# Stick-breaking units two at a time and rotary partners by transfer in a hybrid attention and expert layer

## What was changed

1. **Rotary partners.** The three matmuls of `swap` go. After the evacuation of chunk k, ScalarE issues four transfers of 32 partitions by 1072 tokens from the chunk in SBUF to a buffer `swapped`, each to the partner's partitions. VectorE multiplies that in place; the partner's sign is put into the sine table once (`facing`). `swapped` is one buffer, so ScalarE waits for the rotation before (`rope_done`) ahead of issuing.
2. **Groups of two units.** `GROUPS` holds 33 groups (one or two units). In a group TensorE makes the values of the group before, the scores of the group after, and then gates, turn, gates, turn, gates, with two quarters in each slot.
3. **Buffers.** VectorE writes the differences back into `keep_b`, and `weigh` of unit n waits for the turn of n-2; `wt` has two buffers; `drain_of` moves to ScalarE.
4. **Start of the stage.** The first gate split moves ahead of the first sticks; two gate quarters move ahead of the scores of units 1 and 2 and the first turn; the table load moves ahead of the last evacuation.
5. **Sample values** by kind of rows, then pair, then half of the columns.
6. **Mixing.** The hi and lo parts of `oa` and `ob` are made in thirds.

```diff
+GROUPS = []
+for _n in range(NUNIT + 1):
+    if _n % UPP < 2 or len(GROUPS[-1]) == 2:
+        GROUPS.append([])
+    GROUPS[-1].append(_n)
+NGROUP = len(GROUPS)
+SLOTS_OF = [[2] * (len(_group) + 1) for _group in GROUPS]
+SLOTS_OF[1][2] = SLOTS_OF[1 + (UPP + 1) // 2][2] = 0
+SLOTS_OF[-1] = [0, 0]
...
-        wgt = [r.take(f"wgt{n}", [P, 2, BW]) for n in range(2)]
         left = [r.take(f"left{n}", [P, 2, BW + 1]) for n in range(2)]
-        wt = r.take("wt", [P, 8 * P])
+        wt = [r.take(f"wt{n}", [P, 8 * P]) for n in range(2)]
...
-            def swap(r):
-                pe.wait_ge(s("u_out"), 3 * (r + 2))
-                for j in range(3):
-                    a, b = TCUT[j], TCUT[j + 1]
-                    if j != 1:
-                        pe.wait_ge(s("rope_sin"), 3 * r + (j + 1 if j == 0 else 2))
-                    pe.matmul(ps[:, rope_bank(r, j), 0:b - a], rot, U[:, ROPED[r], a:b], start=True, stop=True
-                              ).then_inc(s("rope_swap"), 1)
-
             for k in range(FIRST):
                 project(k)
-                if k == 1:
-                    pe.wait_ge(s("const_in"), 16 * 12)
-                if k >= 2:
-                    swap(k - 2)
+            pe.wait_ge(s("const_in"), 16 * 12)
+            pe.wait_ge(s("u_out"), 3 * (FIRST - 1))
...
             project_third(0)
-            swap(NROPE - 1)
-            pe.wait_ge(s("rope_done"), 3 * (NROPE - 1))
             project_third(1)
...
-                for a in range(2):
-                    rows = slice(HD * a, HD * a + HD)
+                for k in range(4):
                     for m in range(PAIRS):
-                        h = 2 * m + a
-                        o = ps[rows, OUT_B, DEC * m:DEC * m + DEC]
-                        for k, v in enumerate((cv_b[:, 0, HD * h:HD * h + HD], cv_b[:, 1, HD * h:HD * h + HD],
-                                               vall_m[:, m, rows], vall_s[:, m, rows])):
-                            at = P * (4 * a + k) + DEC * m
-                            x = wt[0:(P, P, META, DEC)[k], at:at + DEC]
-                            last = pe.matmul(o, v, x, start=k == 0, stop=k == 3, skip_group_check=True)
+                        for a in range(2):
+                            rows, h, at = slice(HD * a, HD * a + HD), 2 * m + a, P * (4 * a + k) + DEC * m
+                            v = (cv_b[:, k % 2, HD * h:HD * h + HD], vall_m[:, m, rows], vall_s[:, m, rows])[max(k - 1, 0)]
+                            x = wt[n % 2][0:(P, P, META, DEC)[k], at:at + DEC]
+                            last = pe.matmul(ps[rows, OUT_B, DEC * m:DEC * m + DEC], v, x, start=k == 0 and m == 0,
+                                             stop=k == 3, skip_group_check=True)
...
             b_turn_values(0)
             b_scores(0)
-            b_scores(1)
-            for n in range(NUNIT):
-                if n + 2 < NUNIT and (n + 2) % UPP:
-                    b_scores(n + 2)
-                if n + 2 == NUNIT:
-                    s_scores()
-                for g in gate_pieces(n, 0):
-                    gate_quarter(g)
-                b_turn(n)
-                if n:
-                    b_values(n - 1)
-                for g in gate_pieces(n, 1):
-                    gate_quarter(g)
-                if n and n % UPP == 0:
-                    b_turn_values(n // UPP)
-                if n + 2 < NUNIT and (n + 2) % UPP == 0:
-                    b_scores(n + 2)
-            s_turn()
-            b_values(NUNIT - 1)
+            for g, group in enumerate(GROUPS):
+                before = GROUPS[g - 1] if g else []
+                apart = len(before) == 2 and opens(before[1])
+                for n in before[:1] if apart else before:
+                    b_values(n)
+                for n in units_after(g) if g else ():
+                    if n < NUNIT:
+                        b_scores(n)
+                    else:
+                        s_scores()
+                if apart:
+                    b_values(before[1])
+                if starts_pair(g):
+                    b_turn_values(group[0] // UPP)
+                for k, n in enumerate(group):
+                    for q in gate_pieces(g, k):
+                        gate_quarter(q)
+                    if g == 0:
+                        b_scores(1)
+                    if n < NUNIT:
+                        b_turn(n)
+                    else:
+                        s_turn()
+                for q in gate_pieces(g, len(group)):
+                    gate_quarter(q)
+                if g == 0:
+                    b_scores(2)
             s_values()
...
+            def swap_halves(r):
+
+                act.wait_ge(s("u_out"), 3 * (r + 2))
+                if r:
+                    act.wait_ge(s("rope_done"), 3 * r)
+                for q in range(4):
+                    to, at = HD // 2 * q, HD // 2 * (q ^ 1)
+                    act.dma_start(swapped[to:to + HD // 2, :], U[at:at + HD // 2, ROPED[r], :]
+                                  ).then_inc(s("rope_swap"), 16)
+
             for k in range(FIRST):
                 for j in range(3):
                     evacuate(k, j)
+                if k:
+                    swap_halves(k - 1)
...
+                if n == NUA:
+                    act.preload_act_table_set("sigmoid_and_others")
                 evacuate(FIRST + (n + AHEAD) // 3, (n + AHEAD) % 3)
 
 
-            act.preload_act_table_set("sigmoid_and_others")
...
                 if n >= 2:
-                    act.wait_ge(s("b_scan"), 2 * n - 2)
+                    act.wait_ge(s("b_turn"), TURN_OF_W[n - 2] + 1)
...
             stage_kq(0, 0, EARLY)
-            stage_kq(0, EARLY, SEQ)
...
             gate_round(0)
-            for n in range(NUNIT):
-                weigh(n + 1)
-                if n % UPP == UPP - 3 and n + 3 < NUNIT:
-                    act.wait_ge(s("b_z"), n + 3)
-                    stage_kq(n // UPP + 1)
-                c, j = divmod(n, CYCLE)
-                if j in (1, 2):
-                    gate_sigmoid(3 * c + j - 1)
-                drain_turn(n)
-                if j == 3:
-                    gate_sigmoid(3 * c + 2)
-                if j == 1 and c + 1 < NGATE:
-                    gate_round(c + 1)
-                if n and n % UPP == 0:
-                    drain_values(n // UPP)
-
-            act.wait_ge(s("b_turn"), TURN_OF_W[NUNIT] + 1)
-            act.wait_ge(s("b_pv"), NUNIT)
-            act.activation(wt[:], turned(8), ACT.Copy).then_inc(s("b_turned"), 1)
+            weigh(0)
+            drain_values(0)
+            stage_kq(0, EARLY, SEQ)
+
+            def drain_of(n):
+
+                p, i, lo, hi = UNITS[n]
+                act.wait_ge(s("b_pv"), n + 1)
+                act.activation(U[:, C_QB + p, P * i:P * i + P], ps[:, OUT_B, 0:P], ACT.Copy).then_inc(s("b_out"), 1)
...
+            for g, group in enumerate(GROUPS):
+                after = units_after(g)
+                for n in GROUPS[g - 1] if g else ():
+                    if closes(n):
+                        drain_of(n)
+                if stages_pair(g):
+                    act.wait_ge(s("b_z"), after[-1] + 1)
+                    stage_kq(after[-1] // UPP + 1)
+                if starts_pair(g):
+                    drain_values(group[0] // UPP)
+                for k in range(max(len(group), len(after))):
+                    for f in gates_ending(g, k) if k < len(group) else ():
+                        gate_sigmoid(f)
+                    if k < len(group):
+                        if group[k] < NUNIT:
+                            drain_turn(group[k])
+                        else:
+                            drain_sample()
+                    if k < len(after):
+                        weigh(after[k])
+                    if (g, k) in ROUND_AT:
+                        gate_round(ROUND_AT[g, k])
+                for f in gates_ending(g, len(group)):
+                    gate_sigmoid(f)
...
-            act.activation(oa_hi[:, :, 0:LIVE], U[:, C_QA:C_QA + 4, 0:LIVE], ACT.Copy).then_inc(s("oa_hi"), 1)
-            mix_round(0)
-            act.activation(ob_hi[:, :, 0:LIVE], U[:, C_QB:C_QB + 4, 0:LIVE], ACT.Copy).then_inc(s("oa_hi"), 1)
+            for j in range(3):
+                cols = slice(TW * j, TW * j + TW)
+                for hi, c in ((oa_hi, C_QA), (ob_hi, C_QB)):
+                    act.activation(hi[:, :, cols], U[:, c:c + 4, cols], ACT.Copy).then_inc(s("oa_hi"), 1)
+                if j == 0:
+                    mix_round(0)
...
-                    t, u = ropet[j][:, 0:b - a], U[:, ROPED[r], a:b]
-                    dve.wait_ge(s("rope_swap"), 3 * r + (j + 1))
-                    dve.tensor_tensor(t, ps[:, rope_bank(r, j), 0:b - a], sin[:, a:b], ALU.mult
-                                      ).then_inc(s("rope_sin"), 1)
+                    t, u = swapped[:, a:b], U[:, ROPED[r], a:b]
+                    dve.wait_ge(s("rope_swap"), 16 * 4 * (r + 1))
```

(9 more changed lines are left out.)

100 lines of the change are left out of this document (52 added, 48 removed).

## The computation

```python
u = x @ w_in                       # [qA | kA | vA | qB | kB | vB | gate_A | gate_B]
qa, ka = rope(qa, pos), rope(ka, pos)      # x1*cos - x2*sin, x2*cos + x1*sin on halves of 64 channels
# branch A: chunk-banded attention with sinks, 8 heads over 2 key heads
oa = softmax([qa @ ka.T * 64**-0.5 (masked), sink])[..., :-1] @ va
# branch B: stick-breaking attention, 8 heads, strictly causal
z = einsum('bqhd,bshd->bhqs', q, k) * HEAD_DIM ** -0.5
log_keep = where(before, log_sigmoid(-z), 0.0)
log_later = cumsum(log_keep, reverse=True) - log_keep
w = where(before, exp(log_sigmoid(z) + log_later), 0.0)
ob = einsum('bhqs,bshd->bqhd', w, v)
mix = (sigmoid(ga) * (oa @ w_oa) + sigmoid(gb) * (ob @ w_ob)) @ w_out
h = layer_norm(ALPHA * x + mix)
y = layer_norm(ALPHA * h + hier_moe(h))    # top-1 of 4 groups, top-2 of 8 SwiGLU experts
```

## The kernel as it stood

| what | value |
|---|---|
| median of 3 runs | 1685.82 us (1684.83 to 1686.1) |
| the profiled execution's own time | 1684.63 us |
| its span, first to last instruction | 1682.8 us |
| TensorE busy | 1626.8 us, 97% |
| VectorE, ScalarE, GpSimd busy | 66%, 49%, 16% |
| mean granted TensorE clock | 0.98 |

### Its profile

One profiled execution on the slowest core, in us unless ns is written; L12 is line 12 of the kernel. 1 busy time (PEld: TensorE's weight loads), 2 busy tenths in 40 slices (PEclk: granted clock), 3 DMA queues, 4 the chain that ended last, 5 costly groups with the idle time before them and its releaser, 6 DMA issues. The chain is left out here.

```text
span 1682.8 us, 27755 instructions
## 1 busy us (share of the span) xinstructions
PE 1626.8 (97%) x9534; PEld 1381.2 (82%) x9535; DVE 1107.6 (66%) x1815; ACT 822.6 (49%) x1301; POOL 274.0 (16%) x396
## 2 busy tenths in 40 slices
PE   8999999899999999999995999999999999999995
PEld 8989999788888889998874888888888888888862
DVE  3466666455555554553588874569996568699967
ACT  3134444434434333121222864558885558588853
POOL 0000000000000000002441322222332223223321
PEclk9999999899999998999996999999999999999998
DMA  5111010411111113533235976669997668899966
GB/s 199 38 38 34 26 38 14 162 52 52 52 51 52 52 51 110 200 127 107 74 103 196 386 279 261 255 248 409 413 410 280 248 251 344 332 413 407 414 261 276
DMA packets 64472, 324.67 MB, mean 193 GB/s; under 512 B 7696, under 2 KB 14480, under 8 KB 37744
## 3 DMA queue, kind: packets, MB, share of 16 engines
q1 hardware_dynamic: 52592, 280.68, 43.3%
q0 software_dynamic: 11808, 43.00, 7.0%
HBM read 280.88 MB, written 42.76 MB: 192 GB/s over the span
## 5 line engine op out<-in xcount | busy, mean ns | idle before, releaser
L1852 DVE TENSOR_TENSOR we_lo<-we_raw,we_hi 128x1024 fp32r<-128x1024 f32 x384 | 447.5, 1218 | 9.8 <-ACT we_hi L1336 7.6
L1336 ACT ACTIVATE we_hi<-we_raw 128x1024 fp32r<-128x1024 f32 x384 | 377.7, 1051 | 12.2 <-issue 7.1
L1031 PE MATMUL ps<-we_hi,xb_hi 128*128 128x512 f32 x640 | 254.7, 398 | 2.2 <-DVE xb_lo L1933 2.1
L1033 PE MATMUL ps<-we_hi,xb_lo 128*128 128x512 f32 x640 | 251.6, 393 | 0.0
L1032 PE MATMUL ps<-we_lo,xb_hi 128*128 128x512 f32 x640 | 250.7, 392 | 0.0
L561 PE MATMUL ps<-xT_hi,win_hi 128*128 128x358 f32 (+1 forms) x432 | 145.6, 337 | 8.2 <-DVE win_lo L1438 8.2
L1031 PEld LDWEIGHTS ps<-we_hi,xb_hi 128*128 128x128 f32 x640 | 121.0, 189 | 27.4 <-DVE xb_lo L1933 2.5
L1033 PEld LDWEIGHTS ps<-we_hi,xb_lo 128*128 128x128 f32 x640 | 120.7, 189 | 26.3
L562 PE MATMUL ps<-xT_lo,win_hi 128*128 128x358 f32 (+1 forms) x432 | 141.9, 328 | 0.0
L563 PE MATMUL ps<-xT_hi,win_lo 128*128 128x358 f32 (+1 forms) x432 | 141.5, 328 | 0.0
L1032 PEld LDWEIGHTS ps<-we_lo,xb_hi 128*128 128x128 f32 x640 | 121.0, 189 | 25.0
(11 more groups left out here) (358 smaller groups left out, 3147.8 us busy)
## 6 DMA issues: line engine op xcount, KB each, us to landing
we_raw<-w_moe SPq DMA_DIRECT2D x192, 1024.0 KB, 7.4
win_raw<-w_u SPq DMA_DIRECT2D x18, 512.0 KB, 3.5
gates<-sgt SPq DMA_DIRECT2D x48, 176.0 KB, 1.8
back<-gates SPq DMA_DIRECT2D x8, 1056.0 KB, 6.1
wgate_raw<-w_mix SPq DMA_DIRECT2D x16, 512.0 KB, 3.5
yg<-y_rows SPq DMA_DIRECT2D x8, 1024.0 KB, 8.8
xT_raw<-xT SPq DMA_DIRECT2D x8, 536.0 KB, 8.2
kvb<-U SPq DMA_DIRECT2D x1, 4224.0 KB, 16.6
```

The lines of the kernel that those rows point to most:

```text
L1031: pe.matmul(o, xb_hi[:, k, :], e_hi[half][:, c], start=k == 0, stop=False)
L1033: last = pe.matmul(o, xb_lo[:, k, :], e_hi[half][:, c], start=False, stop=k == KD - 1)
L1336: act.activation(e_hi[n][:, c], e_raw[n][:, c], ACT.Copy).then_inc(s("d_hi" if n == 2 else "e_hi"), 1)
L1852: dve.tensor_tensor(e_lo[n][:, c], e_raw[n][:, c], as_f32(e_hi[n][:, c]), ALU.subtract).then_inc(s("d_split" if n == 2 else "e_split"), 1)
```

## Forecast, written ahead of the run

TensorE, busy 97% of the span, was taken as the bound, so gains come from matmul time, gaps or clock. Terms summed to -21.0 us from the profiled 1684.63 us, 1664.8 against the median, range 1654 to 1676.

## Measured

The edit saved 1.7% of the run time.

The changed kernel takes 1655.93 us (median of 4 runs, 1655.37 to 1656.87), the kernel before 1685.63 (1684.83 to 1686.1) beside it: a ratio of 0.9826, 95% interval [0.9815, 0.9838]. The forecast was 1664.8 with a range of 1654 to 1676: the direction and the range held, but the gain is 29.7 us where 21.0 were worked out. The time also equals that of the rival "the clock holds" (1656.2), but not by its mechanism, as the rows show.

What follows compares the result with a forecast made beforehand.

Steps and rivals of the forecast that it cites:

- the clock holds: Rival: full clock stays at branch A's scores and the tail, and the sigmoids fit; 1656.2 us, chance 0.2.
- swaps 0 to 2: Stage one's evacuation path: three swaps removed at 2.17 us each, 6.5 us gained.
- last two swaps: Ahead of branch A's first scores: VectorE's split of chunk 7's weights begins earlier, 1.0 us gained.
- half clock behind the gap: At branch A's first scores: 6 us idle brings 5.2 us of half clock, 2.6 us lost.
- shape changes, 124: Middle of the stick-breaking stage: 124 fewer tile shape changes at 0.17 us each, 21.1 us gained.
- turns between gates, 57: Middle of the stick-breaking stage: 57 turns between gates cost 0.07 us each, 4.0 us lost.
- sigmoid waits, 27: Middle: 27 gate thirds end ahead of a turn, each stalling 0.1 to 0.2 us, about 3.4 us lost.
- Loss 0.8 us: Start of the stick-breaking stage: gates start at 313.0 instead of 313.9, but 1.7 us of work comes behind them.
- I take 3.0 (bounds 1.9 to 4.1): Tail: sample values take 3.0 us instead of 7.5, at first at full clock; tail gain 3.3 us.
- Sparse work of this length still lets the clock fall: Tail: half clock still costs 0.8 us in the sample values and 2.6 behind them, as before.
- Blocks: Rival: each change of block costs, whatever its shape; 54 fewer gain 9.2 us instead of 17, 1672.6 us, chance 0.12.
- Transfers as the chain: Rival, stage one: transfers taking L make a chunk L + 4.65, deciding from L = 7.1; 1712 at 16.6, chance 0.05.

Runs made afterwards that it cites:

- run six: Changed kernel with 26 value blocks split in two by the gate quarter that stood last in the group before; 1665.31 us, ratio 0.9893.
- run one: Kernel before with the rotary part alone: partner channels by four transfers, no swap matmuls; 1679.48 us, ratio 0.9974.
- run three: Changed kernel with swaps by matmul again and sample values in the old order; 1668.03 us, ratio 0.9902.
- run two: Kernel before with only the sample values' matmuls reordered: key blocks outside, column halves inside, one start per half; 1678.39 us, ratio 0.9962.
- Run four: Changed kernel with sample values in the old order: head outside, key blocks inside, a start per head; 1664.25 us, ratio 0.9882.
- runs five: Changed kernel with 31 turns split in two by the gate quarter that stood behind them; 1663.23 us, ratio 0.9878.
- run seven: Changed kernel with each of a swap's four transfers split by columns in three, twelve issues on ScalarE's queue; 1667.3 us, ratio 0.9907.
- run twelve: Changed kernel with key rests, last rotation and first query rest (VectorE) before chunk 7's split, SyncE issuing two transfers, scores 1 before gates; 1655.95 us.

## Afterwards

### Why the forecast was right, and where its sizes were off

| term | forecast | measured | from |
|---|---|---|---|
| swaps 0 to 2 | -6.5 | -6.2 | end of chunk 5 |
| last two swaps | -1.0 | -1.0 | first scores |
| half clock behind the gap | +2.6 | +2.4 | start of the stage |
| shape changes, 124 | -21.1 | -21.3 | estimate: run six's 0.172 each |
| turns between gates, 57 | +4.0 | +0.2 | 0.004 each |
| sigmoid waits, 27 | +3.4 | +6.6 | start to start |
| start of the stage, clock there | +0.8 | -3.0 | what is left of 17.5 |
| sample values and clock behind | -3.3 | -7.7 | last two rows of the table |
| sum | -21.0 | -30.0 | |

The measured column is of the two traces up to the mixing, 30.0 us; to the end of the traces it is 28.5, and by the medians 29.7.

*Swaps.* Right, with the places forecast: 96 us for the first scores, 6 us idle, half clock behind. The transfers take 6.0 to 6.8 us, not 5; still covered, with less margin than thought.

*Middle.* Shapes, not blocks: right, and the price of a change to within some 1% where run six measured it. The 0.07 for a turn between gates was wrong. Its working charged the turn for "the first transpose takes 0.17 instead of 0.11", but that 0.17 is the gate matmul's own step ahead of it. The row says zero when the steps are laid end to end; so does the rule of the Trainium skill, TensorEngine Tiling (Array Packing), Key Properties, which I weighed and set aside for a misread row. By it the middle would have gained 21, and the trace agrees (21.3 - 0.2).

*Sigmoid waits.* The count was right (27), the size half of what it is. The same 0.07 is in it: a turn of six ends 0.73 after the third's last matmul starts, not up to 0.79, and the bank is free at 0.87. And turns of four and five wait 0.25 to 0.45, where the forecast took all at 0.1 to 0.2. This error and the one before it nearly cancelled (-3.8 and +3.2); the middle's total was right by luck in these two.

*Start of the stage.* The step that failed is "Loss 0.8 us", in two of its parts. The first is "so gates start at 313.0 instead of 313.9", worked out from a landing 5.8 us after the issue. They start 2.7 us earlier against the first value turn, not 0.9. The weights landed 3.6 us after their issue, and what then set the gates was the place of their conversion in ScalarE's list, which the change had moved forward: run one, with an early landing and the old list, has the gates where they were, and run three, with the new list, has them 2.7 earlier. The second is half clock, taken to stay as before. It lasts 3.4 us instead of 10.2. But of the 10.2 before, 4.3 lay ahead of the first gates, which waited for ScalarE and VectorE and not for matmuls. Behind them 6.0 us were at half clock and now 3.4, and 2.6 us less at half clock are 1.3 us. With the 1.6 us of scores and turn that now stand behind the gates, as forecast, that is -2.7 - 1.3 + 1.6 = -2.4 of the -3.0; the remaining 0.6 is not placed. Runs one and three show that each of the two parts shortens the half clock; what in them does so (dense gates right behind the gap, instead of scores, turns and gaps, stand in both traces as the difference in the units' part) was not told apart.

*Tail.* "I take 3.0 (bounds 1.9 to 4.1)" was too high: 2.11, or 0.033 a record, in pairs of the two halves; the lower bound's reasoning was right. The Trainium skill, TensorEngine Tiling (Array Packing), Instruction Overhead, gave an estimate of 1.6, nearer than mine though too low. "Sparse work of this length still lets the clock fall" was wrong in the whole change and partly right in run two (3.4 us instead of 10.2). The forecast took the fall as before for given; its length hung on 7.5 us of sparse matmuls that the change itself removes. Run four, where they come back, has 10.2 us of it. That it is none in the whole change has some luck in it: five of ten traces with the new order have a fall of 3.4 to 6.8 us there.

*Mixing.* Right, as is the sentence that without the thirds some gain would be a wait: 1.0 us.

*The rivals.* Blocks: refuted by runs five and six together. Transfers as the chain: its rule confirmed in run seven, its L not reached. "The clock holds" had its time right and its reasons by half: at the tail it held, at the first scores it did not, and the sigmoids did not fit. That its 1656.2 is so near is luck.

### What to carry to other kernels

Price TensorE's blocks from start to start, laid end to end, and in one pair of rows: the slow first matmul and the early start are two halves of one number. Count changes of the tile's shape, not blocks; then look which buffer turns over at the new boundary, since grouping work moves a wait there that modelled ends hide. Where half clock follows sparse work, the order of many small matmuls can be worth more than their own time; and a few us won by one edit can go to a clock fall elsewhere, so judge an edit by checkpoints in the trace as well as by the total.

### What the runs showed of the hardware beyond the forecast

- Order of small matmuls: 64 records with 32 columns take 2.11 us at full clock with the two column halves in turn and the kinds of rows one after the other, and 8.4 us (0.56 clock) half by half and head by head with one start per head. At full clock a head of the old order takes 0.087 a record (0.06 within a kind of rows, 0.15 at a change between 128 rows and fewer), the new order 0.033.
- Transfers within SBUF: a quarter of a chunk (32 partitions x 1072 columns) lands 3.9 to 4.9 us after its issue, a twelfth mostly 1.9 to 2.0, issues of one queue 0.64 apart. Beside other transfers a twelfth took up to 4.3.
- VectorE and GpSimd slow each other: GpSimd's copy of 128x128 took 1.25 us instead of 0.31 beside a VectorE subtraction, and in run twelve the same VectorE subtraction took 2.19 us instead of 1.22 beside GpSimd's. The Trainium skill, Trainium Architecture — The Big Picture, What this means for kernel authors, has the two share a port pair under an exclusive lock; the rows agree in that each is slower beside the other, and no run here shows the lock itself.
